# Next expert's gate group ahead of the scatter, and the scatter in rounded format

### What is the reference?

```python
def swiglu(h, w_gate, w_up, w_down):
    return (jax.nn.silu(h @ w_gate) * (h @ w_up)) @ w_down

def moe_swiglu(h, router_w, router_b, w_gate, w_up, w_down):
    logits = ...                                   # 8 experts
    top_vals, top_idx = lax.top_k(logits, TOP_K)   # TOP_K = 2
    top_w = jax.nn.softmax(top_vals, axis=-1)
    combine = jnp.sum(jax.nn.one_hot(top_idx, N_EXPERTS, dtype=jnp.float32) * top_w[..., None], axis=-2)
    y = jnp.zeros_like(h)
    for e in range(N_EXPERTS):                     # D_FF_EXPERT = 3584
        y = y + combine[..., e:e + 1] * swiglu(h, w_gate[e], w_up[e], w_down[e])
    return y
```

### What does the change do?

The first gate group of a pass moves out of the loop body's head: it is done once before the loop, and then in each pass before the scatter, for the next one. The last pass is peeled off and has no placement, gather or gate group of a next pass. The scatter takes an exact 0/1 one-hot (place_t, fp32r), taken from the turned wplace by a comparison, and the weight of each slot (slot_weight, the maximum of the row) is applied as the results are read from banks 0 and 1: ScalarE writes a scaled, rounded part ygh, VectorE the remainder ygl. The scatter is two fp32r matmuls per block. The turning of wplace moves behind the scatter, from bank 5 to bank 0, and its copy from ScalarE to VectorE. The splits four to six units ahead across the end of a pass (split_more) go.

```diff
-        wplace, wplace_t, yg = halves(work[:, 0:1, :], 2), work[:, 1, :], halves(work[:, 2:6, :], 2)
+        wplace, place_t = halves(work[:, 0:1, :], 2), mhi[:, 7, :]
+        ygh, ygl = halves(mhi[:, 8:12, :], 2), halves(mlo[:, 8:12, :], 2)
...
-            do["route"](n)
-            do["place"](0)
-            do["gather"](0)
-            do["turn_place"](0)
-            passes = eng.value_load(itab[0:1, 15:16], min_val=NEXP, max_val=NEXP + MORE)
-            split_more(u, 0)
-            with eng.Fori(0, passes) as q:
-                do["turn_copy"](q)
-                for k in range(4):
-                    at = At(u + k, 0, 0, 14 * q)
-                    if k >= SLOTS - LEAD:
-                        split(at.ahead(LEAD))
-                    do["e_gate"](at, k, GROUPS * q)
-                do["turned"](q)
+            def one_pass(q, more):
+
                 part("e_up", u + 4, 14 * q, GROUPS * q)
-                do["place"](q + 1)
+                if more:
+                    do["place"](q + 1)
                 if do["peels"]:
                     group(q, 1, True)
                     with eng.Fori(2, GROUPS) as g:
...
                 do["e_turn"](GROUPS * q + (GROUPS - 1))
-                do["gather"](q + 1)
-                part("e_down", u + GU - 4, 14 * q, GROUPS * q + (GROUPS - 1), False)
-                do["turn_place"](q + 1)
-                do["scatter"](q, u)
+                if more:
+                    do["gather"](q + 1)
+                part("e_down" if more else "e_down_last", u + GU - 4, 14 * q, GROUPS * q + (GROUPS - 1), False)
+                do["combine"](q, u)
+                if more:
+                    do["gathered"](q + 1)
+                    part("e_gate", u + GU, 14 * q, GROUPS * q + GROUPS)
+                do["scatter"](q)
                 do["scatter_add"](q)
-                split_more(u + GU, 14 * q)
-            do["experts_done"](passes)
+                if more:
+                    do["turn_place"](q + 1)
+                    do["turn_copy"](q + 1)
+
+            do["route"](n)
+            do["place"](0)
+            do["gather"](0)
+            do["turn_place"](0)
+            do["turn_copy"](0)
+            turns = eng.value_load(itab[0:1, 14:15], min_val=NEXP - 1, max_val=NEXP - 1 + MORE)
+            do["gathered"](0)
+            part("e_gate", u, 0, 0)
+            with eng.Fori(0, turns) as q:
+                one_pass(q, True)
+            one_pass(turns, False)
+            do["experts_done"](turns)
             do["norm"](m, EPS2, "last")
...
@@ TensorE @@
-            def scatter(q, u):
+            def scatter(q):
                 pe.wait_ge(s["yg_ready"], 2 * q + 2)
                 for o in range(KB):
-                    last = mm(bank[(2, 3, 6, 7)[o // 2]][:, o % 2, :], yg[:, o // 4, P * (o % 4):P * (o % 4) + P],
-                              wplace_t, start=True, stop=True)
+                    out = bank[(2, 3, 6, 7)[o // 2]][:, o % 2, :]
+                    w = slice(P * (o % 4), P * (o % 4) + P)
+                    mm(out, ygh[:, o // 4, w], place_t, start=o % 2 == 0, stop=False, skip_group_check=True)
+                    last = mm(out, ygl[:, o // 4, w], place_t, start=False, stop=True, skip_group_check=True)
...
@@ ScalarE @@
-            def turn_copy(q):
-                act.wait_ge(s["wpt_ready"], q + 1)
-                act.wait_ge(s["ys_ready"], 4 * q + 4)
-                copy(wplace_t, bank[5][:, 0, :]).then_inc(s["wptv_ready"], 1)
...
-            def scatter(q, u):
+            def combine(q, u):
                 act.wait_ge(s["unit_done"], GU * q + (u + GU))
+                act.wait_ge(s["ys_ready"], 4 * q + 4)
+                act.wait_ge(s["wptv_ready"], q + 1)
                 for b in range(2):
-                    copy(yg[:, b, :], wide(b)).then_inc(s["yg_ready"], 1)
+                    A(ygh[:, b, :], wide(b), ACT.Copy, scale=slot_weight[:, :]).then_inc(s["ygh_ready"], 1)
...
@@ VectorE @@
+            def turn_copy(q):
+                dve.wait_ge(s["wpt_ready"], q + 1)
+                dve.wait_ge(s["ys_ready"], 4 * q + 4)
+                nc.vector.tensor_reduce(slot_weight[:, :], bank[0][:, 0, :], AX.X, ALU.max)
+                TS(place_t, bank[0][:, 0, :], 0.0, None, ALU.is_gt).then_inc(s["wptv_ready"], 1)
+
+            def combine(q, u):
+                for b in range(2):
+                    dve.wait_ge(s["ygh_ready"], 2 * q + b + 1)
+                    STT(ygl[:, b, :], wide(b), slot_weight[:, :], ygh[:, b, :].bitcast(F32),
+                        MUL, SUB).then_inc(s["yg_ready"], 1)
```

More of the change, by code:

```diff
@@ L123, in build @@
         token = sb("token", [P, 2])
+        slot_weight = sb("slot_weight", [P, 1])
         pick = sb("pick", [64, HEADS], F32R)
@@ L191, in build @@
                 xtl_ready place_ready xg_ready xgh_ready xgl_ready wpt_ready wptv_ready ht_ready
-                yg_ready ys_ready hadd_ready
+                ygh_ready yg_ready ys_ready hadd_ready
                 out_stored""".split():
@@ L393, in part @@
                 for k in range(4):
[L394 to L399, removed]
+                    at = At(v + k, 0, 0, i)
+                    if kind == "e_down_last":
+                        do["e_down"](at, k, *args)
+                    else:
+                        unit(kind, at, k, *args)
             def group(q, g, first):
@@ L511, in _, with load_pass @@
             sp.wait_ge(s["tab_ready"], 1)
[L512 to L515, removed]
+            turns = sp.value_load(itab[0:1, 14:15], min_val=NEXP - 1, max_val=NEXP - 1 + MORE)
+            def load_pass(q, own):
                 for k in range(PAIRS, DPAIRS):
@@ L529, in _ @@
                             load_deep(k - PAIRS, src)
+            with sp.Fori(0, turns) as q:
+                own = sp.value_load(itab[0:1, bass.ds(q, 1)], min_val=0, max_val=NEXP - 1)
+                following = sp.value_load(itab[0:1, bass.ds(q + 1, 1)], min_val=0, max_val=NEXP - 1)
+                load_pass(q, own)
                 for k in range(PAIRS):
@@ L534, in _ @@
                     load((DENSE // 2 + k) % PAIRS, src)
+            load_pass(turns, sp.value_load(itab[0:1, bass.ds(turns, 1)], min_val=0, max_val=NEXP - 1))
             for q in range(4):
@@ L809, in gather, with gathered @@
                     last.then_inc(s["xg_ready"], 1)
+            def gathered(q):
+                pe.wait_ge(s["xgh_ready"], q + 1)
+                pe.wait_ge(s["xgl_ready"], q + 1)
             def turn_place(q):
                 pe.wait_ge(s["place_ready"], 2 * q + 2)
-                pe.wait_ge(s["xgh_ready"], q + 1)
-                pe.wait_ge(s["xgl_ready"], q + 1)
                 for c in range(2):
-                    last = nc.tensor.transpose(bank[5][:, 0, HALF * c:HALF * c + HALF], wplace[:, c, :], cols("ident"))
+                    last = nc.tensor.transpose(bank[0][:, 0, HALF * c:HALF * c + HALF], wplace[:, c, :], cols("ident"))
                 last.then_inc(s["wpt_ready"], 1)
@@ L835, in e_up @@
                 e_hidden(at, k, 5)
-            def turned(q):
-                pe.wait_ge(s["wptv_ready"], q + 1)
             def banks_free(q):
                 pe.wait_ge(s["hadd_ready"], 4 * q + 4)
+                pe.wait_ge(s["wptv_ready"], q + 1)
             def e_turn(t):
@@ L877, in _ @@
                 "center": nothing, "pool_mix": pool_mix, "sgu_add": nothing, "conv_norm": nothing, "conv": conv, "conv_last": nothing, "route": route, "modulate": nothing, "place": nothing, "gather": gather,
-                "turn_place": turn_place, "turn_copy": nothing, "turned": turned, "e_gate": e_gate, "e_up": e_up, "banks_free": banks_free,
+                "turn_place": turn_place, "turn_copy": nothing, "gathered": gathered, "combine": nothing, "e_gate": e_gate, "e_up": e_up, "banks_free": banks_free,
                 "e_turn": e_turn, "e_down": e_down, "scatter": scatter, "scatter_add": nothing, "experts_done": nothing, "peels": True})
@@ L899, in norm @@
                     elif how == "last":
-                        act.wait_ge(s["hadd_ready"], 4 * last_pass[0] + q + 1)
+                        act.wait_ge(s["hadd_ready"], 4 * last_pass[0] + (q + 5))
                     else:
@@ L1111, in gather, with experts_done @@
                 last.then_inc(s["xgh_ready"], 1)
-            def turn_copy(q):
-                act.wait_ge(s["wpt_ready"], q + 1)
-                act.wait_ge(s["ys_ready"], 4 * q + 4)
-                copy(wplace_t, bank[5][:, 0, :]).then_inc(s["wptv_ready"], 1)
             last_pass = [None]
-            def experts_done(passes):
-                last_pass[0] = passes
+            def experts_done(turns):
+                last_pass[0] = turns
             def e_gate(at, k, t):
@@ L1146, in _ @@
                 "conv": conv, "conv_last": nothing,
-                "modulate": nothing, "place": nothing, "gather": gather, "turn_place": nothing, "turn_copy": turn_copy, "turned": nothing, "e_gate": e_gate,
```

(7 more changed lines are left out.)

### Where does the old version spend its time?

How to read it: one execution, slowest core, us unless ns; L and a number is a source line. 1 busy time by engine, 2 the same in 40 slices (tenths; PEclk the granted TensorE clock), 3 DMA queues, 4 the chain that set the end, 5 groups by cost and what they waited for, 6 DMA issues and landing times.

```text
span 2359.8 us, 42597 instructions
## 1 busy us (share of the span) xinstructions
PE 2279.0 (97%) x14664; PEld 2072.2 (88%) x14664; DVE 1918.2 (81%) x2705; ACT 1519.6 (64%) x2072; POOL 51.4 (2%) x101
## 2 busy tenths in 40 slices
PE   9999999999999998999999799999999999999998
PEld 8889999998999998999989688888888888888887
DVE  6676799767679978777678598989889888989897
ACT  6666555666655555544464387777777777877776
POOL 0000010000001100011000000000000000000000
PEclk9999999999999999999999799999999999999999
DMA  6334587343358852288632498998989898989895
GB/s 244 137 126 181 224 305 272 143 148 137 143 201 293 313 191 90 107 304 300 225 114 90 155 377 331 367 353 338 373 325 373 318 380 314 371 322 381 312 378 224
DMA packets 90940, 606.42 MB, mean 257 GB/s; under 512 B 10096, under 2 KB 10224, under 8 KB 23664
## 3 DMA queue, kind: packets, MB, share of 16 engines
q1 hardware_dynamic: 76896, 554.51, 61.4%
q0 software_dynamic: 13968, 50.86, 6.2%
HBM read 604.29 MB, written 1.05 MB: 257 GB/s over the span
## 4 chain that ended last, share of the span: by engine, by line
PE 86%; DVE 7%; ACT 5%; issue 2%; DVEq 0%; ACTq 0%
PE bank L798 13%; PE bank L800 13%; PE bank L799 13%; PE bank L550 12%; PE bank L551 12%; PE bank L552 12%; DVE area L1438 2%; DVE wlo L1179 2%; ACT whi L893 2%; PE bank L618 2%; PE bank L807 1%; PE bank L861 1%; ACT work L959 1%; PE bank L846 1%; PE bank L564 1%
## 5 line engine op out<-in xcount | busy, mean ns | idle before, releaser
L1179 DVE TENSOR_TENSOR wlo<-raw,whi 128x1024 fp32r<-128x1024 f32 x712 | 847.9, 1219 | 173.5 <-ACT whi L893 173.0
L893 ACT CAST whi<-raw 128x1024 fp32r<-128x1024 f32 x712 | 732.9, 1050 | 75.8 <-PE bank L800 53.4
L550 PE MATMUL bank<-nhi,whi 128*128 128x256 f32 x1936 | 558.3, 288 | 0.0
L551 PE MATMUL bank<-nhi,wlo 128*128 128x256 f32 x1936 | 552.4, 285 | 0.0
L552 PE MATMUL bank<-nlo,whi 128*128 128x256 f32 x1936 | 552.2, 285 | 0.0
L798 PE MATMUL bank<-whi,mhi 128*128 128x512 f32 x1344 | 531.1, 395 | 0.5 <-DVE wlo L1179 0.5
L800 PE MATMUL bank<-whi,mlo 128*128 128x512 f32 x1344 | 525.0, 391 | 0.0
L799 PE MATMUL bank<-wlo,mhi 128*128 128x512 f32 x1344 | 523.9, 390 | 0.0
L1179 DVE TENSOR_TENSOR wlo<-area,whi 128x1024 fp32r<-128x1024 f32 x336 | 390.8, 1217 | 28.7 <-ACT whi L893 28.7
L550 PEld LDWEIGHTS bank<-nhi,whi 128*128 128x128 f32 x1936 | 375.1, 194 | 7.1 <-issue 6.1
L551 PEld LDWEIGHTS bank<-nhi,wlo 128*128 128x128 f32 x1936 | 374.9, 194 | 0.3
(11 more groups left out here) (268 smaller groups left out, 2005.1 us busy)
## 6 DMA issues: line engine op xcount, KB each, us to landing
raw<-weights SPq DMA_DIRECT2D x356, 1024.0 KB, 5.7
area<-weights SPq DMA_DIRECT2D x168, 1024.0 KB, 7.1
area<-ada POOLq DMA_DIRECT2D x96, 512.0 KB, 4.6
par<-params SPq DMA_DIRECT2D x1, 2690.0 KB, 19.2
h<-x_t SPq DMA_DIRECT2D x4, 256.0 KB, 3.9
out_t<-area SPq DMA_DIRECT2D x4, 256.0 KB, 2.3
cond<-cond_rows POOLq DMA_DIRECT2D x1, 512.0 KB, 8.7
par<-params SPq DMA_DIRECT2D x1, 169.0 KB, 3.5
```

Source lines behind the costliest of these rows:

```text
L550: mm(out, whi[:, slot, w], xh, start=start, stop=False, skip_group_check=True)
L551: mm(out, wlo[:, slot, w], xh, start=False, stop=False, skip_group_check=True)
L893: copy(whi[:, at.slot, :], src).then_inc(s["hi_ready"], 1)
L1179: TT(wlo[:, at.slot, :], at.source()[0], whi[:, at.slot, :].bitcast(F32), SUB).then_inc(s["lo_ready"], 1)
```

### How long did it take before?

| | before |
|---|---|
| median of runs | 2360.24 us |
| profiled execution, its time | 2361.54 us |
| its span | 2359.8 us |
| TensorE matmul busy | 2279.0 us, 97% |
| VectorE busy | 1918.2 us, 81% |
| ScalarE busy | 1519.6 us, 64% |
| chain that ended last | PE 86%, DVE 7%, ACT 5%, issue 2% |

### What happened to the run time?

The kernel now needs 0.94% less time.

Four runs of the changed kernel gave a median of 2339.04 us (2337.51 to 2339.75) against 2360.36 us for the kernel before: 21.3 us less, ratio 0.9906, 95% interval 0.9891 to 0.9921. The forecast was 2343 us.

A forecast was written before the change was run, and what follows sets the result against it. The prediction took TensorE to bound the expert stage. From 2360 us it took some 17 us for seven boundaries and 2 for the last pass, and gave back 2 for VectorE: 2343 us, range 2336 to 2352.

The forecast's parts named there:

- 17 us for seven boundaries: Ends of the seven passes before the last: 2.5 us saved at each, some 17 us.
- 2 us for the last pass: Last pass: an unused gather of 3.5 us dropped, about 1.5 us of latency shown, 2 us saved.
- VectorE's lateness: Pass boundaries: VectorE gets some 2.2 us more per pass, finishing splits within a microsecond of TensorE's need; 2 us deducted in total.
- TensorE bounds the stage: Expert stage: only what TensorE itself does or waits for at the end of a pass counts.
- The scatter at 0.11 us per matmul: Scatter at a boundary: 16 rounded matmuls of 256 columns, 1.8 us in place of 3.4.
- The wait was put at 0.94 us of idle time: Before the scatter: TensorE's 0.94 us idle for ScalarE's copy of the results goes, covered by four gate units.
- 1.5 us of exposed latency: Last pass: latency of the turned hidden tile then shows, about 1.5 us.
- a dropped gather: Last pass: an unused gather goes, 32 x 0.11 = 3.5 us.
- Nothing waits for the table loads: ScalarE in each pass: two table loads of 1.28 us may vanish, but nothing waits for them.
- TensorE would wait at each boundary for VectorE's whole backlog (2378 us): Pass boundaries: 2.2 us new work and some 2.5 us moved additions against 2.5 saved, 2378 us; chance of slower 0.04.
- the gain comes from the vanished table loads: ScalarE's passes, rival in the experiments: vanished loads, 16 x 1.28 = 20 us, are the gain; no chance given.

### Why was the prediction right, and where it was off?

The forecast was 2343 us (2336 to 2352) and the kernel took 2339.0 us, against 2360.4 us before.

**The main cause.** The next expert's gate group is put between the last down unit and the scatter, so that TensorE works while the results are read out of PSUM; and under that cover the scatter could change to a format that is cheaper for TensorE and dearer for the engines that prepare it. The step from pass to pass fell from 126.12 to 123.39 us: about 1.2 us in which TensorE stood before the scatter are gone, and the scatter takes 1.9 us and not 3.4. Seven boundaries give 19.1 us, where the medians are 21.3 us apart and the spans of the two profiled executions 22.5 us.

**The two halves do not add up.** With the last pass peeled off in all four, the kernel took 2359.8 us with neither half, 2360.1 us with the rounded scatter alone, 2349.1 us with the gate group ahead alone, and 2339.0 us with both (the last in another set of runs, where the kernel before stood 1.7 us lower than beside the other three). So the order is worth 10.8 us alone, the format nothing alone and 10 us behind the order. The main reason is in the waits before the scatter: 1.29 us idle with neither, 2.36 us with the rounded scatter alone (two scaled remainders on VectorE more), none in the two kernels that have the gate group ahead. So the format shortens a step by 1.56 us behind the order (124.95 to 123.39) and by 0.5 us without it (126.53 to 126.0). Of the 3.7 us that this would still leave, 2.9 us went in the traced execution to a granted clock of half after two of the waits of 2.36 us.

**The peeling of the last pass and the rest** are worth little: with both halves taken back the kernel stood at 0.9991 (0.9981 to 1.0) of the one before.

**The sum.** The forecast took off 17 us for seven boundaries and 2 us for the last pass and put 2 us back for VectorE's lateness. The boundaries gave 19.1 us, nothing was to be put back, and the start of the stage, which the sum left out, gave 2.2 us. All three lie on the same side, so no error hid another, and the number came out 4 us too high for reasons that the rows show.

**Step by step.**

- That TensorE bounds the stage, and that only its own time and waits at a boundary count: right. With the change it goes without a wait from 1345 us, in the first pass, to the last pass.
- The scatter at 0.11 us per matmul, 1.8 us in all: right to 0.1; 16 of them took 1.91 us, 0.12 us each. The wait was put at 0.94 us of idle time; what vanished was 1.2 us, since in the old order the two transposes filled 0.13 us at 2217.80 and TensorE did nothing else until 2219.12. That is 2.73 us per boundary against the 2.5 forecast: 7 x 0.23 = 1.6 us missed.
- The deduction of 2 us for VectorE's backlog: too much. The prediction had VectorE finish within a microsecond of TensorE's need without saying on which side, and it is the good side: in the changed kernel the first split behind the additions ends near 2211.96 us (2210.74 + 1.22) and TensorE comes to it at 2212.88, 0.9 us later. The margin is thin: with 1.3 us more on VectorE per boundary the kernel took 2345.0 us.
- The start of the stage was not in the sum: 2.2 us. The turning of the one-hot no longer waits for the copy of the gathered low part, where TensorE had idled 1.47 us, so the first gate matmul comes 8.5 us after the first gather matmul and not 9.7 us: 1.2 us. The other 1.0 us is the clock: TensorE worked on gate matmuls at half of it for 3.4 us and not 5.5 us. It was granted at 0.50 of full there after a 7.8 us wait. From the first gate matmul to 1345 us it was 0.80 in the changed kernel and 0.65 in the one before, for it rose 11.9 us after the first gather matmul and not 15.2 us. In the traces of all seven kernels with the moved wait it rose after 11.6 to 11.9 us; of the kernel before there is one trace, so chance in that one is not excluded.
- The last pass was put at 2 us, with 1.5 us of exposed latency against a dropped gather. It gave 1.8 us with the end of the kernel, and this is near by luck, for the terms were others. The gather saved 3.6 us and the wait for the hidden tile cost 1.40 us, as forecast. Left out were the shorter scatter, which saved 1.5 us here too, and the wait before it, 2.38 us in place of 0.94 us; the small rest was not taken apart.
- "Nothing waits for the table loads": true of the old order, not of the new one. In the kernel before, TensorE waits from 1345 us to the end of the experts for nothing but ScalarE's copies before the scatter (8 times 0.94 us), and with both halves taken back the loads are gone and the time is still that of before. But with the two loads put back right behind ScalarE's copies the changed kernel took 2348.2 us, and with the same loads in front of them 2338.9 us. Behind the copies a load delays the rounding of a unit for which VectorE then idles 1.62 us, at the boundary, where VectorE has less than a microsecond to give.

**The rivals.** That TensorE would wait at each boundary for VectorE's whole backlog (2378 us) did not come: the additions do stand in front of the splits for the second gate group, but the four up units that TensorE multiplies meanwhile are split before them, and the 5.6 us that it takes for these (2207.30 to 2212.88) cover what VectorE still owes. Another rival is that the gain comes from the vanished table loads: the trace before has 56 of them and the changed one 41, and 15 x 1.28 = 19 us is close to what was measured. It is refuted by the run at 2338.9 us, whose trace has 55.

The Trainium skill, page "ScalarE: Activation LUTs", section "What ACT_TABLE_LOAD costs", gives 1283 ns for a load and some 1380 ns of drain on top, 2.66 us in all. The rows here agree with the first figure (1.28 us) and show no drain: in the kernel with the loads behind the copies the copies end at 2209.16, the load starts at 2209.17, the Sqrt at 2210.47 and the next rounding at 2210.58, so 1.4 us in all.

### What carries over to other kernels?

Put independent work of the bounding engine between the end of an accumulation and the matmuls that read its result; only then change those matmuls to a format that moves work to the other engines, and measure the two together, for each alone may show half or nothing. Then look for the new tight place in the order of the engines at that point and not in their totals: here 82% busy hid a point in each pass at which VectorE has 0.9 us to spare, where 1.3 us more of its work cost 6 us, and two table loads per pass on ScalarE cost nothing in front of a pair of copies and 9 us right behind it.

### What did the runs show of the hardware that was not expected?

- In the kernel with the rounded scatter alone TensorE idled 2.36 us at each of seven boundaries. At two of them a granted clock of half followed (1.2 GHz; 0.55 and 0.59 over 1463 to 1467 us) for some 3.5 us, and rounded matmuls of 256 columns came 0.21 us apart and not 0.12. At the other five it did not happen, nor with 1.29 us of idle time at any boundary. What decides between them is not shown.
- An f32 matmul of 256 columns stands in the trace as two records 0.22 us apart, 0.43 us in all; in rounded format the high and the low part together took 0.24 us.
- A short wait costs TensorE more than the idle time in brackets: with 0.28 us idle for a split the next matmul started 0.67 us after its predecessor (2217.44 to 2218.11), where the steady step is 0.23 us, so 0.44 us were lost. The other 0.16 us are the overlap of records, 0.39 us long at a step of 0.23 us, that the wait takes away.
